# Projection stage: when u is read back, and which engine issues the tap stores

## The edit

The eight loads of u of an even step move from that step, where they stood between the first and the second half of the tables, to the odd step behind it, at the same place. A last read is issued behind the loop if one is left over; with 17 steps that is the one of step 16. The nine stores of a pair's taps (one of `Kz`, eight of `Kst`) move from the sync engine's queue, where they closed a step, to GpSimd, behind the four small operations that finish lag 0. GpSimd takes over the final wait for them; the sync engine waits for `k0_ok` before it stores `lost`.

```diff
--- before.py
+++ after.py
@@ -274,6 +274,12 @@
             sp.dma_start(out=pk_d.rearrange("q p x -> p q x"), in_=pkst.rearrange("p q d r x -> p q (d r x)")).then_inc(pk_out, 16)
             sp.wait_ge(pool_step, 1)
             sp.dma_start(out=r2_d.rearrange("b j c -> j b c"), in_=cwb[0:127]).then_inc(r2_out, 16)
+            def load_u8(s_):
+
+                sp.wait_ge(u_out, 16 * s_ + 16)
+                for t in range(8):
+                    sp.dma_start(out=u8[16 * t:16 * t + 16, :, s_, :], in_=u_dd[s_].rearrange("(g c) (t x) -> t c g x", c=16, t=8)[t]).then_inc(u8_in, 16)
+
             for tau in range(TAUS):
                 if tau < NP:
                     if tau == 0:
@@ -294,12 +300,8 @@
                 if 1 <= tau <= NP:
                     sp.wait_ge(it_ev, 2 * p + 1)
                     sp.dma_start(out=it_d[p, :, 0], in_=ITs).then_inc(it_out, 16)
-                if tau <= NT and tau % 2 == 0:
-
-                    s_ = tau // 2
-                    sp.wait_ge(u_out, 16 * s_ + 16)
-                    for t in range(8):
-                        sp.dma_start(out=u8[16 * t:16 * t + 16, :, s_, :], in_=u_dd[s_].rearrange("(g c) (t x) -> t c g x", c=16, t=8)[t]).then_inc(u8_in, 16)
+                if tau % 2 == 1 and tau - 1 <= NT:
+                    load_u8(tau // 2)
                 if 1 <= tau <= NP:
                     sp.wait_ge(ot_ok, 2 * p + 2)
                     sp.dma_start(out=ot_d[p, :, 1], in_=OTs.rearrange("p r t c -> p (r t c)")).then_inc(ot_out, 16)
@@ -309,18 +311,11 @@
                     sp.wait_ge(hg_ok, 4 * tau)
                     r0 = 4 * (tau - 1)
                     sp.dma_start(out=hg_d[:, :, r0:r0 + 4, :].rearrange("b p r c -> p b (r c)"), in_=hgst.rearrange("p b r c -> p b (r c)")).then_inc(hg_out, 16)
-                if 1 <= tau <= NP:
-                    sp.wait_ge(k0_ok, p + 1)
-                    sp.dma_start(out=k_d[p, :, 31 * 16:32 * 16], in_=Kz).then_inc(k_out, 16)
-                    for j in range(4):
-                        n = 8 if j < 3 else 7
-                        o = 32 + 8 * j
-                        sp.dma_start(out=k_d[p, :, o * 16:(o + n) * 16], in_=Kst[32 * j:32 * j + 32, 0, 0:n].rearrange("p i c -> p (i c)")).then_inc(k_out, 16)
-                        o = 23 - 8 * j + 8 - n
-                        sp.dma_start(out=k_d[p, :, o * 16:(o + n) * 16], in_=Kst[32 * j:32 * j + 32, 1, 8 - n:8].rearrange("p i c -> p (i c)")).then_inc(k_out, 16)
+            if TAUS == NT + 1:
+                load_u8(NT // 2)
+            sp.wait_ge(k0_ok, NP)
             sp.dma_start(out=lo_d[:, :, :], in_=lost).then_inc(lo_out, 16)
             sp.wait_ge(lo_out, 16)
-            sp.wait_ge(k_out, 144 * NP)
             sp.wait_ge(hg_out, 16 * NT)
             sp.wait_ge(u8_in, 128 * (ST + 1))
             sp.wait_ge(ot_out, 32 * NP)
@@ -381,7 +376,16 @@
                     pool.wait_ge(pool_step, steps + 3)
                     pool.tensor_tensor(out=lost[:, p, :], in0=k0[:, 0, :], in1=Kz, op=ALU.subtract).then_inc(k0_ok, 1)
                     steps += 3
+                    pool.wait_ge(k0_ok, p + 1)
+                    pool.dma_start(out=k_d[p, :, 31 * 16:32 * 16], in_=Kz).then_inc(k_out, 16)
+                    for j in range(4):
+                        n = 8 if j < 3 else 7
+                        o = 32 + 8 * j
+                        pool.dma_start(out=k_d[p, :, o * 16:(o + n) * 16], in_=Kst[32 * j:32 * j + 32, 0, 0:n].rearrange("p i c -> p (i c)")).then_inc(k_out, 16)
+                        o = 23 - 8 * j + 8 - n
+                        pool.dma_start(out=k_d[p, :, o * 16:(o + n) * 16], in_=Kst[32 * j:32 * j + 32, 1, 8 - n:8].rearrange("p i c -> p (i c)")).then_inc(k_out, 16)
             pool.wait_ge(wu_cast, 64)
+            pool.wait_ge(k_out, 144 * NP)
 
         @block.tensor
         def _(pe):
```

## The computation

```python
zx = modulate(rmsnorm(h, norm1_g[i]), sh1, sc1) @ w_in[i]
ux = zx[..., :D_S5].reshape(nb, seq, S5_GROUPS, S5_GROUP)
stx_f = s5_scan(ux, disc_f, h0_f, False)
stx_b = s5_scan(ux, disc_b, h0_b, True)
mix = jnp.concatenate([
    s5_mixer(ux, stx_f, stx_b, c_f, c_b, s5_d[i], w_glu[i], b_glu[i]),
    conformer_conv(zx[..., D_S5:], conf_w[i], conf_b[i], conf_ln_g[i], conf_ln_b[i], rows),
], axis=-1)
h = h + g1 * (mix @ w_out[i])
h = h + g2 * conv_ffn(h, norm2_g[i], sh2, sc2, ffn_w_up[i], ffn_conv_w[i], ffn_conv_b[i], ffn_w_down[i], rows)
```

## The kernel as it stood

| | us |
|---|---|
| time, median of 3 runs | 3526.99 |
| lowest and highest run | 3507.8, 3698.63 |
| profiled execution, its own time | 3517.48 |
| its span (slowest core) | 3515.9 |
| spans of the 8 cores | 3476.5 to 3515.9 |
| TensorE busy | 2924.5 (83%) |
| VectorE busy | 1772.7 (50%) |
| ScalarE busy | 1208.1 (34%) |
| GpSimd busy | 492.9 (14%) |
| DMA, sync engine's queue, share of 16 DMA engines' span | 37.4% |
| DMA, GpSimd's queue, the same | 11.6% |
| cast of a quarter of the weights (`wu_d<-wup`), median from issue to landing | 26.9 |
| store of u (`u_dd<-arena`), median from issue to landing | 11.8 |

### Profiler output for the unedited kernel

The page is one execution under the profiler, slowest core; times in us unless marked ns, Lnnn a source line. Parts: engine busy times, 40 slices in busy tenths (PEclk is TensorE's granted clock), DMA queues, the critical chain, the costliest instruction groups (busy, mean ns, idle before and its releaser), DMA issues.

```text
span 3515.9 us, 47207 instructions; the slowest of 8 cores (3476.5 to 3515.9 us)
## 1 busy us (share of the span) xinstructions
PE 2924.5 (83%) x15369; PEld 1413.8 (40%) x15633; DVE 1772.7 (50%) x2981; ACT 1208.1 (34%) x1912; POOL 492.9 (14%) x673
## 2 busy tenths in 40 slices
PE   5377687764567169999999999999999999999997
PEld 2133343454123034444444444444444444444443
DVE  4356465455840065545546446455464465554643
ACT  2254464442225232333224223333242232332421
POOL 1001010100112354111101101101011011011100
PEclk8798898975888689999999999999999999999998
DMA  8677757655555555525425335244253353442531
GB/s 240 122 153 176 162 149 156 138 167 176 154 158 166 140 181 157 150 89 146 130 68 172 116 91 153 89 143 134 71 171 111 91 156 97 132 138 72 162 103 60
DMA packets 281254, 478.19 MB, mean 136 GB/s; under 512 B 134244, under 2 KB 176436, under 8 KB 277811
## 3 DMA queue, kind: packets, MB, share of 16 engines
q1 hardware_dynamic: 251541, 360.81, 37.4%
q0 software_dynamic: 29472, 114.35, 11.6%
HBM read 399.43 MB, written 102.38 MB: 143 GB/s over the span
## 4 chain that ended last, share of the span: by engine, by line
PE 56%; DVE 4%; issue 2%; ACT 2%; SPq 1%; POOL 1%; DMA 0%; DVEq 0%; ACTq 0%; POOLq 0%
PE ps L1478 17%; PE ps L1451 16%; PE ps L1454 14%; PE ps L1412 6%; PE ps L1387 1%; DVE arena L1638 1%; SPq L1242 1%; DVE arena L1582 1%; DVE arena L1591 1%; DVE arena L1629 1%; ACT arena L1498 1%; ACT arena L1542 1%; PE ps L1398 1%; PE ps L1427 1%; DVE arena L1622 1%
## 5 line engine op out<-in xcount | busy, mean ns | idle before, releaser
L1542 ACT ACTIVATE arena<-ps,arena 128x512 f32<-128x512 f32 x352 | 242.0, 687 | 1431.6 <-PE ps L1451 1405.7
L1451 PE MATMUL ps<-arena 128*128 128x512 bf16 x2796 | 678.1, 385 | 3.9 <-ACT arena L1514 2.0
L1454 PE MATMUL ps<-arena 128*128 128x512 bf16 x2754 | 658.1, 379 | 3.3
L1478 PE MATMUL ps<-arena 128*128 128x512 bf16 x2752 | 605.9, 380 | 11.2 <-issue 5.2
L1629 DVE SCALAR_TENSOR_TENSOR arena<-ps,arena 128x504 f32<-128x504 f32 x352 | 261.0, 742 | 493.5 <-ACT arena L1542 493.2
L1451 PEld LDWEIGHTS ps<-arena 128*128 128x128 bf16 x2816 | 277.7, 99 | 337.1 <-issue 19.3
L1454 PEld LDWEIGHTS ps<-arena 128*128 128x128 bf16 x2816 | 276.1, 98 | 334.6 <-issue 4.5
L1478 PEld LDWEIGHTS ps<-arena 128*128 128x128 bf16 x2816 | 274.6, 98 | 337.7 <-issue 9.9
L1679 DVE TENSOR_TENSOR arena<-ps,arena 128x512 f32<-128x512 f32 x128 | 88.6, 692 | 513.2 <-PE ps L1478 513.2
L1631 DVE SCALAR_TENSOR_TENSOR arena<-ps,arena 128x504 f32<-128x504 f32 x352 | 261.4, 743 | 37.3 <-DVE arena L1629 0.9
L1525 ACT ACTIVATE arena<-arena 128x512 f32<-128x512 f32 x352 | 250.6, 712 | 28.4 <-DVE arena L1631 28.4
(11 more groups left out here) (159 smaller groups left out, 2996.5 us busy)
## 6 DMA issues: line engine op xcount, KB each, us to landing
arena<-wu_d SPq DMA_DIRECT2D x352, 512.0 KB, 3.7
arena<-x SPq DMA_DIRECT2D x16, 2048.0 KB, 9.8
y<-arena POOLq DMA_DIRECT2D x64, 512.0 KB, 4.0
arena<-x POOLq DMA_DIRECT2D x56, 512.0 KB, 10.2
arena<-wmod SPq DMA_DIRECT2D x32, 512.0 KB, 4.5
wu_d<-wup POOLq DMA_DIRECT2D x4, 2816.0 KB, 26.9
arena<-wdn POOLq DMA_DIRECT2D x22, 512.0 KB, 5.1
u_dd<-arena SPq DMA_DIRECT2D x9, 1024.0 KB, 11.8
```

The lines of the kernel that those rows point to most:

```text
L1451: mm = pe.matmul(B(bg), lhsT=w[:, k, 128:256], rhs=hn2[:, k, :], start=k == 0, stop=k == 7)
L1454: mm = pe.matmul(B(bv), lhsT=w[:, k, 0:128], rhs=hn2[:, k, :], start=k == 0, stop=k == 7)
L1478: mm = pe.matmul(B(6 + o % 2), lhsT=actb[:, f, s_ * 128:(s_ + 1) * 128], rhs=wd_bf[:, f, hf * 512:(hf + 1) * 512], start=f == 0, stop=f == ...
L1542: act.activation(out=cvb[n % 3], in_=B(pair(n)[0]), func=AF.Copy, scale=fwv[:, f, 1:2]).then_inc(tap0, 1)
```

## Expected

The prediction took busy engines to bound ordinary projection steps and a sync queue blocked by casts to lengthen three. From 3527 us, 36 and 10 us saved gave 3481, then 3478 us with a denser stage; range 3440 to 3515.

## Measured

The edit hardly moved the run time (-0.39%).

| | before | after |
|---|---|---|
| time, median | 3516.16 us (14 runs) | 3501.84 us (14 runs) |
| ratio to before, 95% interval | | 0.9961 (0.9945 to 0.9976) |
| profiled execution, its own time | 3517.48 | 3497.4 |
| its span, slowest core | 3515.9 | 3495.9 |
| DMA of the sync engine's queue, share | 37.4% | 39.1% |

The change is worth 0.39%, some 14 us (0.0039 x 3516), and not the 49 us of the forecast (3527 - 3478). The medians are over all 14 executions, and the ratio leaves out the slow ones (three before, of 3698.6 to 3875.5 us, and four after, of 3631.6 to 3913.3 us, in which one die was granted a lower clock).

A forecast was written before the change was run, and what follows sets the result against it.

The forecast's parts named there:

- What bounds the stage: Projection: engines near their limit in ordinary steps; three steps with a weight cast take 17.6 us extra each as sync's queue stalls.
- the 53 us: Projection's three steps with a cast: their excess over ordinary steps, 3 x 17.6 us.
- near their limit in an ordinary step: Projection's steps of about 30 us: TensorE, ScalarE and VectorE all claimed to be almost fully busy.
- That the change would give two thirds of it back: Steps with a cast: of 53 us excess, about 36 us saved by moving the tap stores to GpSimd.
- both long waits should go: Steps with a cast: ScalarE's 51.2 us for tap stores and VectorE's 48.1 us for the gate store, overlapping, would vanish.
- a third would come back: Steps with a cast: its traffic meets the load of x and table stores, returning a third of 53 us as waits.
- the later start: GpSimd in steps with a cast: nine tap-store issues of about 0.76 us delay the cast some 7 us.
- The late read of u: Even steps of the projection: sync engine no longer waits for u's store; counted 10 us saved, cast steps' tails included.
- The way to the slower side: GpSimd's small stores take some 3 us each, ScalarE waits about 5 us more in 16 pairs: about 3570 us.
- the term counted at 10: Projection: 10 us saved by the late read of u, which removes the sync engine's wait for u's store.
- the term counted at 36: Steps with a cast: about 36 us saved by moving the tap stores, after a third of 53 us returns.

## Looking back

### Why the prediction was wrong

**What bounds the stage: right.** The prediction put the stage's lost time into the three steps in which a cast of a weight quarter holds up the sync engine's queue, 17.6 us each. With the same cast in 16 pieces the changed kernel took 3438.98 us, 0.9781 of before (0.9758 to 0.9804), and its loop over 15 steps was 59 us shorter than with four casts (484.7 to 425.5 us on core 7; 52 us by the median of the eight cores), so the 53 us that the prediction counted for these bursts are real. One of its readings is not: it had ScalarE and VectorE near their limit in an ordinary step. In 30 us of such steps (305 to 335 us before) TensorE was busy for 27.0 us, but VectorE for 20.0 and ScalarE for 18.4.

**That the change would give two thirds of it back: wrong, and this is the main cause.** The prediction said that with the tap stores out of the blocked queue "both long waits should go", and that a third would come back as waits for other stores, 36 us saved. The waits for the tap store and the gate store did go (51.2 to 1.3 us, 48.1 us to none). But all of it came back, as three waits of 25 us for the output table's store. The three steps with a cast took 142.4 us before and 141.8 us after on one core, and on the other seven they became 4.6 to 10.3 us longer. The tap stores were not what was slow; they only stood in the queue when it stopped. With them gone, the sync engine issued the load of x and the next output-table store at once, and those stood in it: they landed 37.3 and 37.7 us after their issue, with the cast, whose own 34.3 us had begun 2 to 3 us later. With the tap stores moved alone, the kernel took 1.001 of before (1.0001 to 1.002), slightly longer: the whole saving of 14 us is that of the late read.

In numbers, by the medians of 24 steps with a cast: the part behind the cast's landing fell from 18.7 to 6.9 us, as the stores that once waited for the taps were already out. Against that, the cast was issued 7.8 us into the step and not 2.7, behind GpSimd's nine tap stores, and took 32.8 us to land and not 24.5. The prediction named the later start and gave it no price, and it took the cast's length from the kernel before. That the cast is longer because of what is beside it is not shown by a run of its own; with the tap stores moved alone it took 31.5 us beside 2.57 MB, with the late read alone 27.4 us beside 0.58 MB.

How the queue is held can be read off: between issue and landing of a cast, the sync engine's queue moved 1,080 packets of 0.50 MB before and 866 packets of 2.65 MB after, while GpSimd's queue held 82.6 and 69.6% of the DMA engines, mostly with packets of 20 KB (2.88 MB in 144 before). The number of packets changed far less than the bytes that they carry. The Trainium skill, "DMA: Bandwidth & Descriptors", section "Queues, rings and completion order", says that each DMA engine goes round between its queues a packet at a time and drains a whole one of typically 9 to 17 descriptors. The trace agrees in that packets are limited rather than bytes. It does not bear out the 9 to 17, if what it calls a packet of the sync queue is one descriptor, which no run here shows: for each one of the cast's 144 it has 7.5 (1,080 / 144) and 6.0 (866 / 144).

**The late read of u: the step right, its size too small.** The prediction took the wait for u's store off the sync engine and counted 10 us. With the late read alone, the kernel took 0.9958 of before (0.9944 to 0.9973), as much as with the whole change (0.9961). The loop became 25.0 us shorter (509.4 to 484.4 us on core 7). By the medians of the eight cores, the three steps behind a cast fell from 107.2 to 86.9 us and the nine ordinary ones from 261.4 to 249.3 us, and the three with a cast rose from 135.9 to 143.4 us. Behind a cast, the reads of the cast's step had waited for u's store, itself issued only when the cast had landed, and the second output-table store had waited behind them into the next step. The prediction also put most of the 63.3 us of waiting for the output table's store down to this; with the late read alone that wait only fell from 59.9 to 46.7 us (core 7).

**The end of the stage: left out.** The read of the last step now comes behind the loop. The last step began its lag 0 operations 28.1 us earlier on core 7, the next block 18.3 us earlier. The time from there to the next block was 7.5 us before, 17.3 us with the change, 18.8 us with the late read alone and 11.4 us with the last read put forward, the same as with the tap stores moved alone. The time beyond that (18.3 us in one profiled pair, 14 us by the ratio of all runs) was not followed.

**The way to the slower side: did not come.** GpSimd's nine issues took 4.6 us for each pair (0.6 us, then 0.50 us each), where the prediction had 0.76 us for each and feared 3 us, and ScalarE waits 1.3 us in all for the taps. The 3570 us that it gave for that case comes out as 3527 - 36 + 80 (16 pairs of 5 us), without its own 10 us for the late read; its own sum of 3481 us and the 80 us make 3561. The Trainium skill, "DMA: Bandwidth & Descriptors", section "Issuing engines are not separate DMA queues", puts it that DMAs of the sync engine and of GpSimd run on the same 16 DMA engines, and that another issuing engine saves only the sequencer's time; the kernel with only the tap stores moved agrees, at 1.001.

**Where the number lay.** The measured 3501.84 us is inside the stated range (3440 to 3515 us), but by its width and not by the sum: the saving was 14 us and not 49, and the sum set out from 3527 us, the median of three executions, where 14 executions gave 3516. The 14 us came from the term counted at 10, and nothing from the term counted at 36.

**A combination that no step of the prediction held.** The tap stores' place is worth nothing while the casts are bursts of 20 to 35 us and more once they are small. With 16 casts the loop took 510.4 us without either half of the change, 464.2 us with the late read and 425.5 us with both (0.9984, 0.9824 and 0.9781 of before). The reason that the traces suggest for the second half is order, which no run tested by itself: with the tap stores on the sync engine, the next output-table store goes out 11.1 us after the gate store and behind the piece of the cast, with them on GpSimd 1.8 us after it and ahead of the cast.

### What to carry to other kernels

When a store's landing time equals that of a large transfer on another queue, the store is only the one that stood there; moving it hands the wait to whatever comes next. Ask how long the large transfer runs against the slack of the staging tiles, and try cutting it together with the order of the queue: here the late read gave 0.4%, with or without the move of the tap stores, the cut alone 0.2% that its interval does not tell from nothing (0.9984, 0.995 to 1.0018), and all of them together 2.2%. Compare such steps on all cores: the slowest core of the kernel before showed no loss where the seven others did. And when a transfer is put one step later in a loop, look for the last one: it falls behind the loop, where nothing hides it.

### What the runs showed of the hardware

- A DRAM to DRAM cast from GpSimd's queue (2816 KB) did not fill the DMA engines, 82.6% of them between its issue and landing before (the sync engine's queue 6.7%), and yet held a store of 1 KB on the sync engine's queue for 25.4 us.
- The cast itself is longer where more is beside it: 24.5 us (median of 24) with 0.52 MB of the sync queue beside it, 32.8 us with 2.61 MB. Not all of that need be the bytes, as the cast took 27.4 us beside 0.58 MB with the late read alone.
- A small store from GpSimd costs it 0.50 us to issue, and most land later than from the sync engine: for the 7 KB tap stores 7.3 us (300 to 345 us of the changed kernel) against 1.9 us before, for the 8 KB ones 5.5 against 1.6; but the first one of a pair, of 1 KB, took 1.7 against 2.8 us.
